# The chunks of h 1064 columns apart instead of 1056 in a four-layer encoder trunk

### Which function is being tuned?

```python
for l in range(DEPTH):                       # DEPTH = 2
    hn = rmsnorm(x, p['norm_mix_pre'][l])
    m = mixer_even(hn, ...) if l % 2 == 0 else mixer_odd(hn, ...)
    x = x + rmsnorm(m, p['norm_mix_post'][l])
    hn = rmsnorm(x, p['norm_ffn_pre'][l])
    f = jnp.square(jax.nn.relu(hn @ p['mlp_up'][l])) @ p['mlp_down'][l]   # 1024 -> 4096 -> 1024
    x = x + rmsnorm(f, p['norm_ffn_post'][l])

def mixer_even(h, ...):                      # gated MLP and a linear recurrence, side by side
    u, v, xb, gb = jnp.split(h @ w_in, [D_A, 2 * D_A, 2 * D_A + D_B], axis=-1)
    ...
    return jnp.concatenate([a_out, b_out], axis=-1) @ w_out

def mixer_odd(h, ...):                       # short gated convolution
    bg, cg, xv = jnp.split(h @ w_in, 3, axis=-1)
    y, new_buf = causal_dwconv(cg * xv, conv_buf, conv_w)
    return (bg * y) @ w_out
```

### What was edited?

Each of the eight chunks of `h_hi` and `h_lo` begins 1,064 columns (4,256 bytes) behind the one before, instead of 1,056 (4,224 bytes). The last eight columns of each chunk aren't used. `mixed` and `gate_w`, which share the space, follow. Each of the two h tiles grows by 256 bytes on a partition; to make room, the tile of ones shrinks from 128 columns to 8, and the small matmuls that keep TensorE at work in the last part stream the identity instead of the ones. Buffers behind `h_hi` move by 256 bytes, those behind `h_lo` by 512, those behind `ones` by 32.

```diff
+HS = TOK + 8
...
         at_h_hi = at_byte[0]
-        h_hi = place("h_hi", [P, CH], F32R)
+        h_hi = place("h_hi", [P, KC * HS], F32R)
         at_h_lo = at_byte[0]
-        h_lo = place("h_lo", [P, CH], F32R)
+        h_lo = place("h_lo", [P, KC * HS], F32R)
...
-        ones = place("ones", [P, P], F32)
+        ones = place("ones", [P, 8], F32)
...
-        h_hi_raw = place("h_hi_raw", [P, CH], F32, at_h_hi)
-        h_lo_raw = place("h_lo_raw", [P, CH], F32, at_h_lo)
+        h_hi_raw = place("h_hi_raw", [P, KC * HS], F32, at_h_hi)
+        h_lo_raw = place("h_lo_raw", [P, KC * HS], F32, at_h_lo)
...
-        gate_w = place("gate_w", [P, 2, HC, P], F32, at_h_lo + 7 * TOK * 4)
-        mixed = place("mixed", [P, KC, TOK], F32, at_h_lo)
+        gate_w = place("gate_w", [P, 2, HC, P], F32, at_h_lo + 7 * HS * 4)
+        mixed = place("mixed", [P, KC, HS], F32, at_h_lo)
...
         def pt(buf, c, t):
-            return buf[:, c * TOK + t * TT:c * TOK + t * TT + TT]
+            c0 = c * (buf.shape[1] // KC) + t * TT
+            return buf[:, c0:c0 + TT]
...
                 for i in range(2):
-                    nc.tensor.matmul(ps[:, a, 0:P], ident[:, :], ones[:, :], start=True, stop=True)
+                    nc.tensor.matmul(ps[:, a, 0:P], ident[:, :], ident[:, :], start=True, stop=True)
```

### What does the profiler show before the change?

One profiled execution on the slowest core, in us unless ns is written; L12 is line 12 of the kernel. 1 busy time (PEld: TensorE's weight loads), 2 busy tenths in 40 slices (PEclk: granted clock), 3 DMA queues, 4 the chain that ended last, 5 costly groups with the idle time before them and its releaser, 6 DMA issues.

```text
span 2202.6 us, 32231 instructions
## 1 busy us (share of the span) xinstructions
PE 2188.8 (99%) x13839; PEld 2174.2 (99%) x13839; DVE 885.1 (40%) x1389; ACT 674.9 (31%) x1158; POOL 93.0 (4%) x108
## 2 busy tenths in 40 slices
PE   9999999999999999999999999999999999999998
PEld 8999999999999999999999999999999999999997
DVE  5766357322322322333843333374223223322335
ACT  6664345202311310333511112454113103202333
POOL 1000000000000000000033331000000000000000
PEclk9999999999999999999999999999999999999999
DMA  6111422111111111131311114221111111111232
GB/s 217 49 40 39 137 75 82 49 41 46 49 49 49 46 42 49 49 130 46 118 49 39 48 49 137 66 81 58 40 48 49 49 49 41 47 49 48 60 116 79
DMA packets 228893, 143.02 MB, mean 65 GB/s; under 512 B 5248, under 2 KB 227408, under 8 KB 228752
## 3 DMA queue, kind: packets, MB, share of 16 engines
q1 hardware_dynamic: 228304, 140.89, 21.1%
q0 software_dynamic: 416, 0.07, 0.0%
q10 hardware_dynamic: 32, 0.01, 0.0%
HBM read 119.22 MB, written 21.73 MB: 64 GB/s over the span
## 4 chain that ended last, share of the span: by engine, by line
PE 91%; DVE 0%; issue 0%; ACT 0%; DVEq 0%
PE ps L671 30%; PE ps L672 30%; PE ps L674 30%; PE ps L715 1%; PE ps L724 0%; PE ps L787 0%; DVE f L1355 0%; DVE f L1373 0%; PE ps L810 0%; DVE mixed L1594 0%; DVE x_old L1751 0%; DVE h_lo L1600 0%; PE ps L791 0%; DVE mixed L1575 0%; DVEq L188 0%
## 5 line engine op out<-in xcount | busy, mean ns | idle before, releaser
L671 PE MATMUL ps<-x_hi,w_all 128*128 128x352 f32 x2328 | 760.3, 327 | 1.3 <-DVE x_lo L1390 1.3
L672 PE MATMUL ps<-x_lo,w_all 128*128 128x352 f32 x2328 | 746.6, 321 | 0.0
L674 PE MATMUL ps<-x_hi,w_all 128*128 128x352 f32 x2304 | 739.0, 321 | 0.0
L671 PE MATMUL ps<-h_hi,w_all 128*128 128x352 f32 x1728 | 559.3, 324 | 0.0
L674 PE MATMUL ps<-h_hi,w_all 128*128 128x352 f32 x1728 | 554.1, 321 | 0.0
L672 PE MATMUL ps<-h_lo,w_all 128*128 128x352 f32 x1728 | 554.0, 321 | 0.0
L671 PEld LDWEIGHTS ps<-x_hi,w_all 128*128 128x128 f32 x2328 | 436.8, 188 | 5.4 <-issue 1.8
L672 PEld LDWEIGHTS ps<-x_lo,w_all 128*128 128x128 f32 x2328 | 437.9, 188 | 2.2
L674 PEld LDWEIGHTS ps<-x_hi,w_all 128*128 128x128 f32 x2304 | 432.0, 187 | 0.0
L918 ACT CAST w_all<-w_all_raw 128x1024 fp32r<-128x1024 f32 x168 | 176.0, 1047 | 517.3 <-DMA w_all_raw<-in_mlp_down_dram 319.3
L672 PEld LDWEIGHTS ps<-h_lo,w_all 128*128 128x128 f32 x1728 | 324.8, 188 | 0.0
(11 more groups left out here) (218 smaller groups left out, 1478.0 us busy)
## 6 DMA issues: line engine op xcount, KB each, us to landing
w_all_raw<-in_mlp_up_dram SPq DMA_DIRECT2D x60, 512.0 KB, 4.1
w_all_raw<-in_mlp_down_dram SPq DMA_DIRECT2D x60, 512.0 KB, 4.2
x_save<-f SPq DMA_DIRECT2D x12, 1408.0 KB, 6.4
x_old<-x_save SPq DMA_DIRECT2D x12, 1408.0 KB, 11.4
w_all_raw<-in_c_w_in_dram SPq DMA_DIRECT2D x22, 512.0 KB, 3.8
w_all_raw<-in_w_in_even_dram SPq DMA_DIRECT2D x15, 512.0 KB, 4.0
x_rows<-in_x_prompt_dram SPq DMA_DIRECT2D x8, 512.0 KB, 7.6
w_all_raw<-in_w_out_even_dram SPq DMA_DIRECT2D x6, 512.0 KB, 4.2
```

What stands on the lines that cost most here:

```text
L671: nc.tensor.matmul(dst, wh, hi, start=(i == 0), stop=False)
L672: nc.tensor.matmul(dst, wh, lo, start=False, stop=False)
L674: last = nc.tensor.matmul(dst, wl, hi, start=False, stop=(i == KC - 1))
```

### How fast was the old version?

| what | value |
|---|---|
| time, median of 3 runs | 2204.11 us (2204.06 to 2204.23) |
| the profiled execution's own time | 2204.47 us |
| its span | 2202.6 us |
| granted TensorE clock over the span | 0.999 |
| TensorE matmul busy | 2188.8 us (99%), 13,839 instructions |
| TensorE weight load busy | 2174.2 us (99%) |
| VectorE busy | 885.1 us (40%) |
| ScalarE busy | 674.9 us (31%) |
| GpSimd busy | 93.0 us (4%) |
| DMA | 143.02 MB, mean 65 GB/s |

### What did the forecast say?

The prediction took TensorE to bound the kernel, at 91% of the chain of waits. Its sum was zero for the matmuls, 914 us for those streaming h before and after, so it forecast 2204.3 us, between 2201.5 and 2208.0 us.

### Faster or slower?

Change in run time: +0.44%.

| | before | after |
|---|---|---|
| time, median | 2204.23 us (2204.06 to 2204.54, 5 runs) | 2213.77 us (2213.27 to 2214.98, 5 runs) |
| span of the profiled execution | 2202.6 us | 2211.9 us |
| granted TensorE clock | 0.999 | 0.999 |

The kernel is slower by 9.5 us: the ratio is 1.0044, with a 95% interval of 1.003 to 1.0059. That is outside the predicted range.

A forecast was written before the change was run, and what follows sets the result against it.

The forecast's parts named there:

- TensorE bounds the kernel: The chain of waits is 91% TensorE, nearly all on three matmul lines of 30% each.
- only the pace of the 5,760 matmuls that stream h could change: In 240 units of 24 matmuls; no matmul of the units is added or dropped, x keeps its two places.
- the moved buffers and the smaller tile of ones: Buffers behind h and the tile of ones: said to change no size on the path.
- nothing in the rows ties them to the place of the start: Some 12 ns of each 159 ns matmul beyond 146.7 ns, alike with x and h, taken as independent of start place.
- the term of zero for the matmuls that stream h: Matmuls streaming h: 5,760 x 159 ns = 914 us before and after, so no change.
- within 0.2%: Whole kernel: time stays within 0.2% of before, 4.4 us either way; chance 0.79.
- the k-steps 128 bytes apart: Half of the k-steps before start 128 bytes from the others modulo 256 and were said to keep the same pace.
- the 321 ns that the prediction gave for all: Profile records of matmuls: 321 ns each, overlapping, whether x or h, high or low half, is streamed.
- 0.77 ns on each h matmul: Every matmul streaming h would need this much for a shift of 0.2%, 4.4 us.
- The stated way to a slower time: Half of 5,760 h matmuls: extra fetch, 3.3 ns, adding 9.6 us, giving 2213.8 us; slower by over 0.2%: 0.13.
- The fast rival: Matmuls streaming h: 12 ns is a two-place conflict, 69 us would go, to 2135 us; faster by over 0.2%: 0.08.

### Why was the prediction wrong?

The main cause of the measured outcome: TensorE's pace depends on where in the partition the streamed operand starts, with the weights where they lie, and the new spacing moves six of the eight k-steps of h from good places to worse ones. Over the 216 units that stream h with weights in the rotating slots (`w_all`), a matmul took 161.0 ns instead of 159.2. With the old spacing and the h tiles 32, 64 or 96 bytes later the kernel took 2209.0, 2208.0 and 2221.2 us, against 2204.2 us before. The changed spacing uses all four pairs of places (0, 32, 64 and 96 bytes on modulo 256, each with its partner 128 bytes further) equally, which by these runs costs 6.4 of the 9.5 us that it lost. The other 3.1 us aren't explained by the pairs taken one at a time. That the sequence of places counts too is shown: the same starts with the k-steps in the order 0, 4, 2, 6, 1, 5, 3, 7 took 2211.1 us instead of 2213.8.

Point by point:

- That TensorE bounds the kernel, and that only the pace of the 5,760 matmuls that stream h could change, was right. In the stretch from 619.9 us on, 195 of them take 31.41 us after the change and took 31.01 us before; 195 that stream x take 31.0 us in both. The granted clock is 1.00 in these stretches. With the spacing alone undone the kernel took 2204.4 us, so the moved buffers and the smaller tile of ones, which the prediction took for free, are free.
- The step that failed is "nothing in the rows ties them to the place of the start", said of the 12 ns that a matmul takes beyond its 352 columns, and with it the term of zero for the matmuls that stream h. The term measured 1.86 ns a matmul, 9.6 us in all, over the 5,184 with weights in `w_all`. The prediction argued from the fact that half of the k-steps start 128 bytes from the others and x paces like h. But x and h shared the same two places, and the kernel before holds no start at 32, 64 or 96 bytes from these, so it couldn't speak for the six k-steps that moved there. An absence of evidence was given 79% for "within 0.2%".
- Nor do the k-steps 128 bytes apart keep quite the same pace, as the prediction said: in the kernel before, the three matmuls of a k-step take 479 and 476 ns in turn (the table below). And in the 24 units that stream h with weights in x, the last twelve distances between starts average 161.1, 158.9 and 161.1 ns for the first, middle and last third of the tokens. From one third to the next the streamed operand starts 128 bytes further modulo 256 and the weights stay; the last third stands as the first does, and paces like it. So the trace of before held a difference in pace of 2.2 ns between places.
- The profile's records of the first of the three matmuls of a k-step average 327 ns (x) and 324 ns (h) and not the 321 ns that the prediction gave for all. Nothing hung on it.
- The prediction itself worked out the size that mattered: 0.77 ns on each h matmul, half a per cent of its 159 ns, is all that 0.2% of the time needs. With 99% of the span in one kind of instruction, the claim "same" needs a pace known to a few tenths of a nanosecond at the new places. Measured were 160.0, 160.2 and 162.1 ns for the three new pairs.
- The stated way to a slower time, one more fetch of 3.3 ns at starts on odd multiples of 32 bytes, named 2213.8 us, and the kernel took 2213.8. The agreement is luck. The pair 32 bytes on costs 0.8 ns a matmul and not 3.3, the pair 96 bytes on 2.9 ns, and the pair 64 bytes on, which that mechanism had for free, 0.7 ns. The odd multiples together account for (4.7 + 17.0) / 4 = 5.4 us and not 9.6.
- The fast rival, 12 ns as a conflict between two places and a time of 2135 us, had no part: eight places are slower than two.

The place of the streamed operand isn't all: that of the weights counts as well. In the 20 units that stream x with weights in h, moving h by 32 bytes moves the weights alone, and the last twelve distances of a unit went from 160.3 to 161.2 ns. In the 24 units that stream h with weights in x they went from 160.4 to 160.8 ns with h alone 32 bytes later, and back to 160.4 with x, and so the weights, moved by 32 bytes too. The Trainium skill, in "SBUF — State Buffer", section "A bandwidth-pool intuition that's wrong (but worth ruling out)", gives TensorE a second, independent read port for the weights. No run here tests the port itself; what the runs show is that the pace isn't indifferent to where the weights lie. The same page, under "Operand start alignment", lets an fp32 operand start at any multiple of 4 bytes and says of its measurements "This is about legality, not speed". All starts here are legal by it, and at four bases of h the times are 2204.2, 2209.0, 2208.0 and 2221.2 us.

What stays open: what inside TensorE or SBUF makes the places unlike, and which function of the two places sets the pace. No run moved the weights in the rotating slots modulo 256, so for these units, where nearly all of the loss arose, a stream's own place and its place against the weights can't be told apart. Once a unit has settled, the distances in the trace repeat within a nanosecond from unit to unit. For the first third of the tokens, averaged over the MLPs' down units, the sums of the three distances of each k-step are, in ns:

```
k-step              0    1    2    3    4    5    6    7
before            479  476  479  476  479  476  479  476
after             480  480  482  482  498  478  483  490
h 96 bytes later  483  490  483  492  483  491  483  491
```

One k-step of the changed kernel costs 19 ns more than before and another 14, the rest 1 to 6. K-step 4 starts at the pair of places that before has, and takes 498 ns where it took 479. So it isn't its own place that costs these 19 ns, but what it is mixed with; no rule for it was found. The run with the k-steps in another order also changed the order of the weights' slices, which is not separated from that of the streams. And bases at finer steps than 32 bytes weren't tried.

### What carries over to other kernels?

Where nearly all of the span is one kind of matmul back to back, the start address of the streamed operand is a quantity to be tuned and to be kept. Note it modulo 256 bytes, together with that of the weights; it was worth up to 2% of pace here (159.0 to 162.1 ns). A padding that spreads the starts is no remedy by itself: here all starts were at good places already, and it brought in worse ones and a further cost that comes with their sequence. Before a run is read as moving one buffer alone, add up the gaps ahead of each buffer: two runs here were meant to move the weights by 32 bytes and moved them by 512. Readings of the kernel before speak for the addresses they contain and for no others, so a change of layout calls for a range wide enough for half a per cent either way.

### What did the runs show of the hardware?

- The pace of float32r matmuls with 352 columns, in one stretch at granted clock 1.00, was 159.0 ns with the h stream and the rotating weights at their places of before, and 160.0, 160.2 and 162.1 ns with the stream 32, 64 and 96 bytes further on.
- The records' own length of a matmul hides most of it: the mean went from 321 to 323 ns, as they overlap; the starts show 159.0 against 161.1 ns.
- The place of the weights counts too: with x unmoved and weights in h moved by 32 bytes, the settled pace of 20 units went from 160.3 to 161.2 ns.
- The sequence of starts counts beside the starts: 31.41 us in the order 0 to 7, 31.31 us with the even k-steps first.
